# Second layer's conditioning sums on TensorE in four column groups in place of VectorE, and chunk loads in another order

## The chip, the cores and the metric

The kernel runs on one core of one Trainium2 chip. The metric is the device time of one execution in microseconds (us). The runs of the kernel before gave 3208.06, 3206.6 and 3201.66 us, with a median of 3206.6.

## The reference

Two layers of a decoder trunk, 512 tokens of 1024 channels, all in float32. Each layer takes six rows of 1024 numbers (shift, scale and gate of two halves) from the conditioning vector `c`, and uses them around a token mixer and an expert layer:

```python
c_act = jax.nn.silu(c)
for l in range(DEPTH):
    mod = c_act @ w_ada[l] + b_ada[l]
    sh1, sc1, g1, sh2, sc2, g2 = jnp.split(mod, 6, axis=-1)
    h = rms_norm(x, norm1_gain[l]) * (1.0 + sc1[:, None]) + sh1[:, None]
    ...
    y = token_mixer(h, w_in[l], w_out[l], ...)
    x = x + g1[:, None] * y
    h = rms_norm(x, norm2_gain[l]) * (1.0 + sc2[:, None]) + sh2[:, None]
    x = x + g2[:, None] * peer_ffn(h, peer_wq[l], peer_subkeys[l], peer_u[l], peer_v[l])
```

The token mixer runs sliding-window attention, a diagonal state-space model and a latent attention beside each other and projects them. The expert layer `peer_ffn` picks for each token 128 of 16384 experts (8 heads, the best 16 of 128 x 128 key pairs each), gathers their rows of `peer_u` and `peer_v`, and sums. The product `c_act @ w_ada[l]` is what the change is about, for the second layer's first five rows: 1024 x 5120 numbers of weights, 20 MB, for one vector.

## The kernel before, in words

**Tiles and stages.** 512 tokens are four tiles of 128 per layer, so there are eight tiles. For a tile, a background program runs in steps: first norm and transposes, the eight chunks of the input projection (line 836) with the state-space scans beside them, attention by heads (steps 19 to 31), the output projection (L1004), second norm, the eight query chunks (L1051) with a score each (L1036), and the routing of the heads on VectorE. A foreground program works on pairs of gathered expert rows: GpSimd gathers rows of 8 KB per token (1 MB a gather) into eight ring slots (L686), VectorE makes dot products (L2010), ScalarE the gates, TensorE the weighted sum (L1094), which gives the ring slot back. Each engine's program interleaves background steps of the next tile with the pairs of this one; the steps at which that happens are written by hand (`at(j, step)`, `yield`). For tile 0 there is no foreground: everything up to the first pair is the prologue, some 240 us, of which this change is a part.

**The second layer's conditioning.** The first layer's rows are made in the prologue by TensorE from chunks of `w_ada` that come in `WB` and `WF`, in matmuls of 32 output columns in four column groups (`ada_dot`, L722, and `first_columns`, L700). For the second layer, 20 chunks of 1 MB (`p_ahead`) are loaded ahead, into four of the ring's slots, which the gathers don't use yet. `chunks_ahead` (L513) on SyncE's queue asks for them; a chunk past the fourth first waits until the slot's old chunk has been summed (`ahead_acc`). Two chunks hold all 1024 input channels for 512 columns, a half row; ten half rows are the five rows. `sum_ahead` on VectorE (L1625, L1628) sums a half row in eight instructions of 128x512, one for each group of 128 channels, each multiplied by a column of `CC` (the conditioning vector); the running sum lies in `XM` or `H2`. The 80 instructions are dealt out over the prologue by `add_ahead(j, count)`: 8 ahead of the first rotation, 8 ahead of the second, 32 in the attention loop, 11 after it, 5 in the output projection, and 16 between the second norm and the routing. `reduce_ahead` (L751, L755) on TensorE then sums the 128 partitions of a row by a column of ones, and adds the bias; ScalarE stores the result (`keep_ahead`).

**The order of the work.** The queues are in order. SyncE's queue asks for all weights, in the order that its program is written in; a load that waits holds up all behind it. GpSimd's first gather waits for the last half row (`ahead_acc` of 10) and for the first head's indices. TensorE's first pair comes behind the eighth score, in the order of its program.

## Time and profile before

| What | Value |
| --- | --- |
| median of three runs | 3206.6 us |
| the three runs | 3201.66 to 3208.06 us |
| span of the profiled execution, from its first to its last instruction | 3215.4 us |
| busy share of the span: TensorE, VectorE, ScalarE, GpSimd | 73%, 73%, 47%, 36% |
| mean granted TensorE clock, as a share of 2.4 GHz | 0.85 |
| bytes moved | 1303.66 MB, 405 GB/s over the span |

For the profiled execution the profile gives the span alone. It is 8.8 us above the median of the runs, which were taken without it. How to read it: a row of the stretches gives the busy time of each engine and the granted clock (1.00 is 2.4 GHz, 0.50 is 1.2 GHz) with the share of time in which the DMA engines moved packets. The chain of waits gives, in order of time, the work that ended last, each piece followed back to what released it; "issue" in it is time for which nothing that the profile shows was waited for. In a timeline the brackets hold the idle time of that engine before the instruction, and what ended it. A float32 matmul of the program appears as two instructions, so x16 in the trace are eight of the program.

### The profile page before, as it was taken

To read this page: it belongs to the slowest core of one execution; us is meant where nothing else is said; L and a number is where in the kernel's file an instruction comes from. 1 tells how busy PE (TensorE), PEld (TensorE's weight loads), DVE (VectorE), ACT (ScalarE), POOL (GpSimd) and SP (SyncE) were. 2 spreads that over 40 slices of the span, in tenths; PEclk is the share of its full clock that TensorE was granted. 3 is DMA by queue.
4 is the path that set the end of the run, shared out by engine and by line. 5 is a ranking of instruction groups with operands and counts; after the bars stand their busy time and mean duration, and the time that the engine had idled before them with its cause. 6 is when DMAs were issued, how large, how long until landed. Compare 5 with 4: busy or idle time off the path is not lost.

```text
span 3215.4 us, 45279 instructions
## 1 busy us (share of the span) xinstructions
PE 2361.4 (73%) x15268; PEld 1207.0 (38%) x15268; DVE 2331.9 (73%) x6338; ACT 1513.5 (47%) x4895; POOL 1165.1 (36%) x1029
## 2 busy tenths in 40 slices
PE   7776678677876878857787777877787687876565
PEld 5373335333452434514243333534345243441111
DVE  6587856778668778777767785687866877688554
ACT  2325454445535455454544545444553545544443
POOL 0004333344333334333434333334333334434443
PEclk8788889888898899879798787988899799987777
DMA  9879999999999999999999999999999999999997
GB/s 359 358 280 397 412 407 408 415 417 411 420 410 420 417 415 406 419 419 419 410 410 419 418 418 392 407 420 420 406 414 414 421 420 417 403 419 414 422 421 326
DMA packets 204318, 1303.66 MB, mean 405 GB/s; under 512 B 26541, under 2 KB 42125, under 8 KB 52534
## 3 DMA queue, kind: packets, MB, share of 16 engines
q0 software_dynamic: 147456, 1073.81, 81.0%
q1 hardware_dynamic: 55910, 226.31, 17.7%
q8 instruction: 121, 1.98, 0.2%
q14 instruction: 111, 0.91, 0.1%
q10 hardware_dynamic: 720, 0.66, 0.1%
HBM read 1295.81 MB, written 7.16 MB: 405 GB/s over the span
## 4 chain that ended last, share of the span: by engine, by line
DMA 39%; PE 29%; DVE 16%; ACT 8%; issue 5%; POOL 3%; SPq 0%; ACTq 0%; POOLq 0%; DVEq 0%
DMA ringbuf<-in_p_uv,IDX 35%; PE PS L1094 13%; DVE ringbuf L2010 8%; PE PS L1004 3%; POOL ringbuf L686 3%; PE PS L1051 3%; PE PS L836 3%; DMA WB<-in_p_wi 2%; ACT v_th L1459 2%; ACT v_w L1468 2%; ACT DIAG L1475 2%; DMA WB<-in_p_ada 1%; PE PS L913 1%; PE PS L722 1%; ACT v_sq L1456 1%
## 5 line engine op out<-in xcount | busy, mean ns | idle before, releaser
L686 POOL DMA_INDIRECT ringbuf<-in_p_uv,IDX x1024 | 1164.8, 1137 | 2022.9 <-PE PS L1094 1649.2
L1094 PE MATMUL PS<-ringbuf,DIAG 64*64 64x512 f32 x8192 | 1243.3, 732 | 619.3 <-ACT DIAG L1475 580.4
L2010 DVE SCALAR_TENSOR_TENSOR ringbuf<-ringbuf,H 128x1024 f32<-128x1024 f32 x1024 | 1238.0, 1222 | 573.9 <-DMA ringbuf<-in_p_uv,IDX 564.9
L1094 PEld LDWEIGHTS PS<-ringbuf,DIAG 64*64 64x64 f32 x8192 | 305.1, 154 | 1260.4 <-ACT DIAG L1475 795.5
L1456 ACT ACTIVATE v_sq<-v_y 128x2 f32<-128x2 f32 x512 | 104.2, 203 | 1283.5 <-DVE ringbuf L2010 1260.1
L1459 ACT ACTIVATE v_th<-v_sq,v_y 128x1 f32<-128x1 f32 x1024 | 340.5, 380 | 17.1
L1468 ACT ACTIVATE v_w<-v_th,v_g 128x1 f32<-128x1 f32 x800 | 265.9, 379 | 38.2 <-ACT v_th L1459 1.1
L1051 PEld LDWEIGHTS PS<-HT,WB 128*128 128x128 f32 x1920 | 253.6, 213 | 53.9 <-issue 53.9
L1051 PE MATMUL PS<-HT,WB 128*128 128x128 f32 x1920 | 269.7, 300 | 0.8 <-ACT HT L1382 0.8
L1475 ACT ACTIVATE DIAG<-fold,v_w 128x64 f32<-128x64 f32 x800 | 234.6, 340 | 13.0
L836 PE MATMUL PS<-WB,HT 128*128 128x256 f32 (+2 forms) x816 | 177.9, 374 | 37.9 <-DMA WB<-in_p_wi 37.9
L836 PEld LDWEIGHTS PS<-WB,HT 128*128 128x128 f32 x816 | 147.0, 198 | 97.1 <-DMA WB<-in_p_wi 58.8
L1036 PE MATMUL PS<-SKT,QP 128*128 128x128 f32 x256 | 55.1, 345 | 106.2 <-ACT QP L1404 100.5
L1811 DVE CUSTOM_DVE_ANT_0 PB<-PS,BM 128x128 f32<-128x128 f32 (+3 forms) x96 | 47.1, 491 | 109.5 <-PE PS L913 102.6
L1004 PE MATMUL PS<-KEEP,HT 128*128 128x256 f32 x512 | 120.7, 390 | 2.0 <-ACT HT L1368 2.0
L1004 PEld LDWEIGHTS PS<-KEEP,HT 128*128 128x128 f32 x512 | 96.8, 194 | 42.3 <-issue 30.0
L1036 PEld LDWEIGHTS PS<-SKT,QP 128*128 128x128 f32 x256 | 41.0, 228 | 134.4 <-ACT QP L1404 106.0
L2010 DVE DVE_READ_ACCUMULATOR ringbuf<-ringbuf,H 128x1 f32 x1024 | 84.5, 83 | 0.0
L1888 DVE MAX8 T<-SC 128x8 f32<-128x128 f32 x224 | 65.2, 291 | 20.8 <-ACT SC L1388 16.9
L1468 ACT ACTIVATE v_w<-v_th,v_y 128x1 f32<-128x1 f32 x224 | 74.5, 379 | 11.0 <-ACT v_th L1459 0.7
L2015 DVE TENSOR_TENSOR v_g<-v_y,GATE 128x2 f32<-128x2 f32 x400 | 64.4, 161 | 13.9
L1340 ACT ACTIVATE PB<-PB,NMX 128x128 f32<-128x128 f32 (+3 forms) x96 | 53.1, 553 | 35.6 <-DVE NMX L1811 34.3
(325 smaller groups left out, 2496.9 us busy)
## 6 DMA issues: line engine op xcount, KB each, us to landing
WB<-in_p_wq SPq DMA_DIRECT2D x60, 1024.0 KB
WB<-in_p_wi SPq DMA_DIRECT2D x37, 1024.0 KB
ringbuf<-in_p_ahead SPq DMA_DIRECT2D x20, 1024.0 KB, 8.1
WB<-in_p_ada SPq DMA_DIRECT2D x16, 1024.0 KB
ringbuf<-in_p_uv,IDX POOLq DMA_INDIRECT x1024
WF<-in_p_ada SPq DMA_DIRECT2D x12, 1024.0 KB, 11.6
WB<-in_p_wi SPq DMA_DIRECT2D x14, 768.0 KB
KEEP<-in_p_wo SPq DMA_DIRECT2D x8, 1024.0 KB, 16.8
```

Source lines behind the costliest of these rows:

```text
L686: pool.indirect_dma_start(out=ring[n % RING], out_offset=None, in_=table, in_offset=bass.IndirectOffsetOnAxis(ap=IDX[:, k % 2, s:s + 1], a ...
L836: last = pe.matmul(PS[:, 4 + i % 2, 0:w], HT[:, k, :], weights(n)[:, k * w:(k + 1) * w], start=(k == 0), stop=(k == KD - 1))
L1004: last = pe.matmul(PS[:, 6 + i % 2, 0:WIDE], HT[:, k, :], wt[:, k * WIDE:(k + 1) * WIDE], start=(k == 0), stop=(k == KD - 1))
L1036: last = pe.matmul(PS[:, 6 + i % 2, h * P:(h + 1) * P], QP[:, i % 2, h * P:(h + 1) * P], SKT[:, m % 2, h * P:(h + 1) * P], start=True, sto ...
L1051: last = pe.matmul(PS[:, 4 + i % 2, h * P:(h + 1) * P], weights(n)[:, k * WIDE + h * P:k * WIDE + (h + 1) * P], HT[:, k, :], start=(k == 0 ...
L1094: mm = pe.matmul(PS[half:half + HALF, 2 * c + r, :], DIAG[r * HALF:(r + 1) * HALF, (n + q) % DIAGS, :], row[r * HALF:(r + 1) * HALF, D + c ...
L1456: act.activation(SQY[:, b, :], Y[:, b, :], ACT.Square, scale=GELU_S / GELU_T).then_inc(squared, 1)
L1459: th = link.mark(act.activation(TH[:, b, q:q + 1], SQY[:, b, q:q + 1], ACT.Tanh, scale=Y[:, b, q:q + 1], bias=Y[:, b, q:q + 1]))
L1468: w = link.mark(act.activation(W[:, b, q:q + 1], TH[:, b, q:q + 1], ACT.Identity, scale=y[:, b, q:q + 1], bias=y[:, b, q:q + 1]))
L1475: act.activation(DIAG[:, n % DIAGS, :], fold[:, :] if plain else DIAG[:, n % DIAGS, :], ACT.Copy, scale=W[:, b, q:q + 1]).then_inc(diag_in, 1)
L1888: step(dve.max(tops[:, part], values))
L2010: dve.scalar_tensor_tensor(row, row, GELU_T, H2[:, k % 2, :], ALU.mult, ALU.mult, accum_out=Y[:, b, q:q + 1]).then_inc(dotted, 1)
```

## The change

VectorE's sums go. In their place TensorE makes a half row by eight matmuls (`half_row_ahead`), in four column groups of 32: each multiplies a column of `CC`, repeated over 32 output columns, with 512 columns of a chunk. Four groups run beside each other, so that a PSUM bank then holds four partial sums, each on 32 partitions alike. VectorE (half rows 0 to 5) or ScalarE (6 to 9) copies the bank to where the sums lay (`keep_half`); `reduce_ahead` picks one partition of each group by a column of `SEL`, so the constant `ONE` goes. A slot is free as soon as TensorE has read both its chunks, and SyncE's waits on `ahead_acc` now wait for TensorE. The places of the half rows in TensorE's program are written out; the loads are asked for at other places.

```diff
         def sp_program(sp):
...
                 if j == 0:
                     sp.wait_ge(skew_in, 16)
-                    chunks_ahead(2)
+                    chunks_ahead(4)
...
                 if j == 0:
+                    chunks_ahead(2)
                     for i, c in enumerate(late[early:]):
                         chunk(c)
-                        if i in (1, 3, 5, 7):
+                        if i in (1, 3):
                             chunks_ahead(2)
                     keep(0)
...
                     keys(0, 1)
+                    chunks_ahead(2)
                     for i in range(2, 8):
                         chunk(("wq", 0, i))
                         if i == 3:
-                            chunks_ahead(4)
+                            chunks_ahead(2)
...
+            def half_row_ahead(g):
+                if g == 0:
+                    pe.wait_ge(bias_copied, 2)
+                elif 2 <= g < 6:
+                    pe.wait_ge(ahead_kept, g - 1)
+                for k in range(KD):
+                    m = 2 * g + k // 4
+                    if k % 4 == 0:
+                        pe.wait_ge(ahead_in[m % AHEAD_SLOTS], 16 * (m // AHEAD_SLOTS + 1))
+                    s = 32 * (k % 4)
+                    last = pe.matmul(PS[s:s + 32, ahead_bank(g), :], CC[:, k:k + 1].to_broadcast([P, 32]),
+                                     ahead_chunk(m)[:, k % 4 * 2 * WIDE:(k % 4 + 1) * 2 * WIDE],
+                                     start=(k < 4), stop=(4 <= k), skip_group_check=True)
+                last.then_inc(ahead_acc, 1)
...
                 yield START[j] + 4
+                if j == 0:
+                    half_row_ahead(0)
...
                 yield at(j, 12)
+                if j == 0:
+                    half_row_ahead(1)
...
                 yield at(j, 13)
+                if j == 0:
+                    half_row_ahead(2)
...
                 outputs(1)
+                if j == 0:
+                    half_row_ahead(3)
...
                         logits(i)
+                    if j == 0 and i in (3, 6):
+                        half_row_ahead(i // 3 + 3)
...
                     spread_row(1, 2)
+                    half_row_ahead(6)
...
                 yield at(j, 41)
                 if j == 0:
+                    half_row_ahead(7)
+                    half_row_ahead(8)
                     reduce_ahead(3)
...
+                    if j == 0 and i == 2:
+                        half_row_ahead(9)
...
+            def keep_half(g):
+                act.wait_ge(ahead_acc, g + 1)
+                if g % 2 == 0:
+                    act.wait_ge(ahead_mm, g // 2 - 1)
+                act.activation(ahead_sums(g // 2)[:, g % 2 * 2 * WIDE:(g % 2 + 1) * 2 * WIDE], PS[:, ahead_bank(g), :],
+                               ACT.Copy).then_inc(ahead_kept, 1)
```

TensorE around the first outputs of tile 0 (L824, now L843: state-space outputs, out of `ZB`; L850, now L873: transposes of the projection), before:

```order
L836 MATMUL PS<-WF,HT 128x192 x16
L824 MATMUL PS<-ZB_102,CW 32x128 x4
L824 MATMUL PS<-ZB_99,CW 32x128 x4
L824 MATMUL PS<-ZB_103,CW 32x128 x4
L824 MATMUL PS<-ZB_101,CW 32x128 x4
L850 MATMUL PS<-CPK,PRJ 128x128 x3
```

and with the change:

```order
L855 MATMUL PS<-WF,HT 128x192 x16
L755 MATMUL PS<-ringbuf,CC 32x512 x8
L843 MATMUL PS<-ZB_101,CW 32x128 x4
L843 MATMUL PS<-ZB_98,CW 32x128 x4
L843 MATMUL PS<-ZB_102,CW 32x128 x4
L843 MATMUL PS<-ZB_100,CW 32x128 x4
L755 MATMUL PS<-ringbuf,CC 32x512 x8
L873 MATMUL PS<-CPK,PRJ 128x128 x3
```

Two half rows (L755, out of the ring) now stand one before and one behind the outputs, ahead of the transposes.

TensorE from the spreading of rows (L766, now L783) through the output projection (L1004, now L1032) to the first query chunks (L1051, now L1081) and scores (L1036, now L1066), before:

```order
L766 MATMUL PS<-ROWS,CPK 128x256 x8
L984 MATMUL PS<-CPK,H_53 128x128 x8
L1004 MATMUL PS<-KEEP,HT 128x256 x32
L766 MATMUL PS<-ROWS,CPK 128x256 x4
L751 MATMUL PS<-H_53,ONE 32x256 x4
L755 MATMUL PS<-ADB,CPK 32x256 x4
L1023 MATMUL PS<-CPK,H_53 128x128 x8
L1051 MATMUL PS<-HT,WB 128x128 x16
```

and with the change:

```order
L783 MATMUL PS<-ROWS,CPK 128x256 x8
L755 MATMUL PS<-ringbuf,CC 32x512 x8
L1012 MATMUL PS<-CPK,H_53 128x128 x8
L1032 MATMUL PS<-KEEP,HT 128x256 x32
L783 MATMUL PS<-ROWS,CPK 128x256 x4
L755 MATMUL PS<-ringbuf,CC 32x512 x16
L768 MATMUL PS<-H_53,SEL 32x256 x4
L772 MATMUL PS<-ADB,CPK 32x256 x4
L1053 MATMUL PS<-CPK,H_53 128x128 x8
L1081 MATMUL PS<-HT,WB 128x128 x16
```

Half row 6 stands between the spread rows and the transposes of the mixed heads, half rows 7 and 8 between the last spread row and the reduction, ahead of the transposes of the second norm (L1023, now L1053).

SyncE from the last loads ahead of the attention loop to the first query weights, before (BM are bias bands, KEEP the output projection, SKT the keys):

```order
L513 DMA ringbuf<-in_p_ahead 128x2048 x2
L626 DMA BM_109<-skew 128x128 x7
L493 DMA WF<-in_p_ada 128x2048 x2
L513 DMA ringbuf<-in_p_ahead 128x2048 x2
L493 DMA WB<-in_p_ada 128x2048 x2
L513 DMA ringbuf<-in_p_ahead 128x2048 x2
L493 DMA WF<-in_p_ada 128x2048 x2
L513 DMA ringbuf<-in_p_ahead 128x2048 x2
L493 DMA WF<-in_p_ada 128x2048 x2
L513 DMA ringbuf<-in_p_ahead 128x2048 x2
```

and with the change:

```order
L515 DMA ringbuf<-in_p_ahead 128x2048 x4
L628 DMA BM_108<-skew 128x128 x7
L515 DMA ringbuf<-in_p_ahead 128x2048 x2
L495 DMA WF<-in_p_ada 128x2048 x2
L515 DMA ringbuf<-in_p_ahead 128x2048 x2
L495 DMA WB<-in_p_ada 128x2048 x2
L515 DMA ringbuf<-in_p_ahead 128x2048 x2
L495 DMA WF<-in_p_ada 128x2048 x4
L501 DMA KEEP<-in_p_wo 128x2048 x4
L495 DMA WB<-in_p_wq 128x2048 x2
```

Four conditioning chunks in place of two are asked for ahead of the bands, two more directly behind them, and the last four now one pair ahead of the third query chunk and one behind the fourth.

## Rows read from the trace of the kernel before

**Rows 1.** Busy time in stretches; columns: stretch, length, engines, granted clock, DMA share, GB/s.
```profile
200.00:250.00 50.00, 39.33 (x306) 31.68 (x304) 42.12 (x173) 15.90 (x55) 11.90 (x13) 0.86 0.84 323
...
500.00:1000.00 500.00, 377.22 (x2521) 205.66 (x2513) 369.35 (x1030) 235.34 (x764) 192.78 (x168) 0.88 1.01 413
...
2000.00:3000.00 1000.00, 741.74 (x4843) 379.16 (x4842) 752.79 (x2066) 487.05 (x1583) 392.17 (x347) 0.87 1.01 415
...
240.00:248.00 8.00, 6.16 (x40) 2.10 (x44) 5.61 (x17) 6.38 (x24) 2.72 (x3) 0.72 0.54 185
```
**Rows 2.** Chain of waits, first 262 us; columns: start, length, what.
```profile
157.62 6.09 PE PS L766 x16
...
166.61 14.07 PE PS L1004 x64
...
190.46 6.76 PE PS L1051 x32
...
198.38 7.15 PE PS L1051 x64
...
233.00 3.83 issue
...
240.72 5.53 PE PS L1094 x32
```
**Rows 3.** Groups of VectorE instructions, first 240 us: busy, mean ns | idle before.
```profile
L1628 DVE SCALAR_TENSOR_TENSOR XM<-ringbuf,CC,XM 128x512 f32<-128x512 f32 x42 | 31.6, 751 | 1.7
L1628 DVE SCALAR_TENSOR_TENSOR H<-ringbuf,CC,H 128x512 f32<-128x512 f32 x28 | 21.0, 751 | 1.0
...
L1661 DVE TENSOR_TENSOR ZB<-PS,CS 128x512 f32<-128x512 f32 x2 | 1.4, 692 | 2.0 <-PE PS L815 2.0
```
**Rows 4.** Timeline of VectorE at the start of the routing.
```profile
194.06 5.54 DVE L1628 SCALAR_TENSOR_TENSOR XM<-ringbuf,CC,XM 128x512 f32<-128x512 f32 x7
199.52 0.29 DVE L1888 MAX8 T<-SC 128x8 f32<-128x128 f32 x1
```
**Rows 5.** Chain of waits: column-group matmuls in the attention loop, and a row's reduction.
```profile
110.30 1.87 PE PS L722 x16
...
116.12 1.87 PE PS L722 x16
...
120.41 0.64 PE PS L739 x2
121.05 1.00 PE PS L722 x16
...
125.02 1.00 PE PS L722 x16
...
220.45 0.94 PE PS L751 x8
221.39 1.01 PE PS L755 x8
```
**Rows 6.** Timeline of TensorE: instructions behind its waits (in brackets).
```profile
43.85 6.68 PE L793 MATMUL PS<-HT,WF 128*128 128x128 f32 x32 [3.28 <-DMA WF<-in_p_wi]
...
79.50 0.55 PE L850 MATMUL PS<-CPK,PRJ 128*128 128x128 f32 x3 [2.33 <-ACT PRJ L1276]
...
97.78 1.49 PE L879 MATMUL PS<-CPK,QM 128*96 128x128 f32 x6 [7.39 <-DVE KC L1752]
...
187.71 1.97 PE L1023 MATMUL PS<-CPK,H 128*128 128x128 f32 x8 [4.18 <-DVE H L1870]
```
**Rows 7.** SyncE's loads of two chunks at 77 us: timeline, then DMA issues with landing.
```profile
76.98 1.40 SPq L513 DMA_DIRECT2D ringbuf<-in_p_ahead  x2
...
ringbuf<-in_p_ahead SPq DMA_DIRECT2D x2, 1024.0 KB, 17.3
```
**Rows 8.** Stretch of the first layer's first column matmuls (L700, four column groups); columns as in Rows 1.
```profile
24.00:28.00 4.00, 4.00 (x32) 2.22 (x24) 3.86 (x5) 1.40 (x5) 0.00 (x0) 0.50 1.03 386
```
**Rows 9.** Timeline of GpSimd: the first gather.
```profile
210.19 1.08 POOL L686 DMA_INDIRECT ringbuf<-in_p_uv,IDX  x1 [209.35 <-DVE IDX L1962]
```

More of the change, by code:

```diff
@@ L312, in build @@
         ring = [ringbuf[:, b, :] for b in range(RING)]
-        ONE = place("ONE", [P, 8])
         base = top
@@ L398, in build @@
         ahead_in = [sem(f"ahead_in{b}") for b in range(AHEAD_SLOTS)]
-        ahead_step, ahead_acc, ahead_mm, ahead_ev, ahead_gain, ng_in, one_set = (
-            sem(f"ah_{s}") for s in ("step", "acc", "mm", "ev", "gain", "ng_in", "one_set"))
+        ahead_acc, ahead_kept, ahead_mm, ahead_ev, ahead_gain, ng_in = (
+            sem(f"ah_{s}") for s in ("acc", "kept", "mm", "ev", "gain", "ng_in"))
         rows_mm, g1_ev, pick_in = sem("rows_mm"), sem("g1_ev"), sem("pick_in")
@@ L446, in ahead_sums, with ahead_bank @@
             return (XM, H2)[r % 2][:, 1, :]
+        def ahead_bank(g):
+            return (3, 2, 3, 2, 3, 2, 5, 4, 7, 1)[g]
         def ahead_stored(eng):
@@ L750, in reduce_ahead @@
                 for q in range(4):
-                    last = pe.matmul(PS[32 * q:32 * q + 32, AHEAD_BANKS[r], 0:WIDE], ONE[:, 0:1].to_broadcast([P, 32]),
+                    last = pe.matmul(PS[32 * q:32 * q + 32, AHEAD_BANKS[r], 0:WIDE], SEL[:, 0:1].to_broadcast([P, 32]),
                                      ahead_sums(r)[:, q * WIDE:(q + 1) * WIDE], start=True, stop=(AHEAD[r] < 2), skip_group_check=True)
@@ L1373, in tile @@
                 act.activation(mixed(j).rearrange("p (b c) -> p b c", b=2), spread, ACT.Copy).then_inc(g1_ev, 1)
+                if j == 0:
+                    keep_half(6)
                 yield at(j, 39)
@@ L1378, in tile @@
                 if j == 0:
+                    keep_half(7)
+                    keep_half(8)
                     keep_ahead(3)
@@ L1408, in tile @@
                         score_ev(0)
+                    if j == 0 and i == 4:
+                        keep_half(9)
                     if j == 0 and i == 6:
@@ L1610, in setup, with keep_half @@
                 link(dve.tensor_tensor(BBS[:, 1, :, :], BBS[:, 1, :, :], BT[:, :, :], ALU.add), k_dve)
-            def sum_ahead():
-                made = 0
-                for g in range(AHEAD_CHUNKS // 2):
-                    r = g // 2
-                    total = ahead_sums(r)[:, g % 2 * 2 * WIDE:(g % 2 + 1) * 2 * WIDE]
-                    if g % 2 == 0 and r >= 2:
-                        dve.wait_ge(ahead_mm, r - 1)
-                    for k in range(KD):
-                        m = 2 * g + k // 4
-                        if k % 4 == 0:
-                            dve.wait_ge(ahead_in[m % AHEAD_SLOTS], 16 * (m // AHEAD_SLOTS + 1))
-                        w = ahead_chunk(m)[:, k % 4 * 2 * WIDE:(k % 4 + 1) * 2 * WIDE]
-                        if k == 0:
-                            ins = dve.tensor_scalar(total, w, CC[:, k:k + 1], None, ALU.mult)
-                        else:
-                            dve.wait_ge(ahead_step, made)
-                            ins = dve.scalar_tensor_tensor(total, w, CC[:, k:k + 1], total, ALU.mult, ALU.add)
-                        if k < KD - 1:
-                            ins.then_inc(ahead_step, 1)
-                            made += 1
-                        else:
-                            ins.then_inc(ahead_acc, 1)
-                        yield
-            def add_ahead(j, count):
-                if j == 0:
-                    for _ in range(count):
-                        next(ahead_sum, None)
+            def keep_half(g):
+                dve.wait_ge(ahead_acc, g + 1)
+                if g % 2 == 0 and g >= 4:
+                    dve.wait_ge(ahead_mm, g // 2 - 1)
+                dve.tensor_copy(ahead_sums(g // 2)[:, g % 2 * 2 * WIDE:(g % 2 + 1) * 2 * WIDE],
+                                PS[:, ahead_bank(g), :]).then_inc(ahead_kept, 1)
             def norm1(j):
@@ L1691, in products @@
                     link(dve.tensor_tensor(CAR[:, 1, 4 * h:4 * h + 4], p2[:, :, P - 1], p3[:, :, P - 1], ALU.add), carried)
-                add_ahead(j, KD)
+                if j == 0:
+                    keep_half(0)
                 for _ in rotate(0):
@@ L1718, in tile @@
                 products(1)
+                if j == 0:
+                    keep_half(1)
+                    keep_half(2)
                 yield at(j, 16)
@@ L1760, in tile @@
                 if j == 0:
+                    keep_half(3)
                     dve.wait_ge(ng_in, 64)
@@ L1819, in tile @@
                         next(late, None)
-                    if i < 8:
-                        add_ahead(j, KD // 4 if i == 7 else KD // 2)
+                    if j == 0 and i in (3, 6):
+                        keep_half(i // 3 + 3)
                 yield at(j, 32)
```

10 lines of the change are left out of this document (1 added, 9 removed).

## The prediction

> **What bounds the kernel now.** I read the stretches first, then the chain of waits, then the engines one by one over the first 260 us. In the stretches [rows 1] the DMA share is 1.01 from 500 to 1000 us and from 2000 to 3000 us: there the 16 DMA engines have no free time, and the bytes that the gathers and weights move don't change. Before that the share is 0.84 (200 to 250), and 0.54 in 240 to 248, the last hole. So the whole change can only move the moment at which the permanent load begins, and each microsecond by which it moves is one microsecond of the time. This moment is set by the first pair's matmuls on TensorE at 240.72 [rows 2], since the gathers after the first eight wait for ring rows that those matmuls give back.
>
> What leads to 240.72 is TensorE's work: the chain of waits [rows 2] runs through L1004 (14.07), L1051 (6.76, 7.15) and then a wait of 3.83 before the last score. VectorE's sums do not stand in it. They are 70 instructions of 751 ns, 31.6 + 21.0 = 52.6 us, and ten slightly shorter first ones [rows 3], and each stands where VectorE would have waited for TensorE. The clearest place is the last one: VectorE ends its last sum at 199.60 and begins routing at 199.52 [rows 4]; the scores that it needs come from the score matmuls between L1051's first part and its second, which starts at 198.38 [rows 2], and one copy. So the sums hold routing back by less than 199.52 - 198.38 = 1.1 us.
>
> **The change, part by part.** Removed from VectorE: 52.6 us and the ten first sums. I price this gain at 1.1 us at most on the first gather, which is issued at 210.19 when routing's IDX is done [rows 9], and at nothing on the first pair, whose chain is TensorE's. The sums' cover was TensorE's own work, and that gets longer.
>
> Added to TensorE: ten half rows. One is eight matmuls of 512 columns, in four column groups; L722 is eight of 256 columns in the same form, at 1.00 us at the full clock and 1.87 at half [rows 5]. A half row is thus 2.0 or 3.7 us, all ten 20 to 37 us. Added to VectorE and ScalarE: six and four copies of 128x512 out of PSUM. The nearest row is L1661, 692 ns [rows 3]; they stand where both engines wait, and in none of the ten places is another instruction of the chain late because of 0.7 us. I put them at nothing; without that cover they would be 10 x 0.7 = 7 us.
>
> Half row by half row, against the waits of TensorE [rows 6]:
> - *Half row 0*, ahead of L793: TensorE waits there 3.28 us for a weight chunk, at half clock. 3.7 - 3.3 = +0.4.
> - *Half rows 1 and 2*, around the first output matmuls, ahead of L850: a wait of 2.33, at full clock. 2 x 2.0 - 2.3 = +1.7; +3.4 if the second runs at half clock.
> - *Half row 3* stands where TensorE waits 7.39 us ahead of L879, but it needs the chunks that are asked for at 76.98 and landed 17.3 us later [rows 7]. SyncE now asks 1.3 us later, as it waits for half row 1 first; the second chunk is there at 95.5 to 96.3. Then half of a half row (1.9, cold) and the reduction L751 and L755 (0.94 + 1.01 [rows 5]), which now stand behind it: 100.1 at the latest, against 97.78. That is +2.3. It does not add to the 0.4 + 1.7 before it, since those also end in this wait: the larger counts, **+2.3** (0.8 to 3.8).
> - *Half rows 4 and 5*, in the attention loop, where TensorE goes from one instruction to the next: all of it counts. The loop runs at half clock at 110 to 118 and at full from 121 [rows 5]. One at each level: **+5.7** (4.0 to 7.4).
> - *Half row 6*, between the spreading of two rows and the transposes: no wait there. **+2.0** (to 3.7).
> - *Half rows 7 and 8* stand in the wait of 4.18 ahead of L1023 [rows 6]: 4.0 against 4.18, **0**. If the clock falls meanwhile, 7.4 - 4.2 = +3.2. If the filled wait keeps the clock up, L1051 takes 7.15 / 2 = 3.6 in place of 6.76 [rows 2] and L1023 half of its 1.97: -4.1.
> - *Half row 9*, in the query loop: +2.0 on TensorE, but a wait of 3.83 for the last keys follows [rows 2], which is longer. I take **0** (to 2.0), as the row of the wait is the nearer one.
>
> Chunk loads: SyncE now stands at four places in front of a half row on TensorE, not of a sum. Queued behind it are conditioning chunks and query weights. The latest case is query chunk 4, behind the last two conditioning chunks: it is asked for when half row 7 ends, 2.0 us ahead of L1023, and wanted after four chunks of L1051 and half row 9: 2.0 + 2.8 (187.71 to 190.46) + 6.76 + 7.15 + 3.6 + 2.0 = some 24 us later [rows 2, 6]; the slow landing above took 17.3. Nothing is late.
>
> TensorE changes between whole-array and four-group matmuls 20 times more. The row shows L739 ending at 120.41 + 0.64 = 121.05 and L722 starting at 121.05 [rows 5]: no gap, so I add nothing. The Trainium skill, TensorEngine Tiling, section Key Properties, says that changing the tiling mode drains the engine; by that the sum would be higher by 20 drains, whose length it doesn't give and which this trace does not show.
>
> Sum: 2.3 + 5.7 + 2.0 + 0 + 0 = **+10.0 us**. The ends: 0.8 + 4.0 + 2.0 - 4.1 + 0 = +2.7, and 3.8 + 7.4 + 3.7 + 3.2 + 2.0 = +20.1. The profiled execution has a span of 3215.4 us, 8.8 above the median of the runs shown, 3206.6 (3201.66 to 3208.06); I add the difference to the median: **3216.6 us**. A measurement of this kernel tells about 0.2%, 6.4 us, from no change.
>
> **The rivals.**
> *The clock pays half of it back (same).* Half rows 7 and 8 keep TensorE busy to L1023, so that the clock does not fall there, and the others cost full-clock prices: the low end, +2.7, 3209.3 us. For it: the clock is down at 190.46 only after the wait of 4.18. Against it: TensorE was busy for all of 24 to 28 us, with matmuls of exactly this form, and was granted 0.50 [rows 8].
>
> *The clock stays up everywhere (faster).* The half rows fill the waits ahead of L793 and in the attention loop as well, and the upper level holds from the first tile on. Then L793 takes 3.3 less than its 6.68 [rows 6]; three turns of the attention loop take 125.02 - 121.05 = 3.97, not 116.12 - 110.30 = 5.82 [rows 5], 5.6 less; L766's 16 take 2.6 less than 6.09, as L1004's 64 of the same columns take 14.07 [rows 2]; and L1023 and L1051 4.1 less: 15.6 against 0.8 + 4.0 + 2.0 paid, -8.8, 3197.8 us. It decides from the point at which 6.8 + 6.4 = 13.2 us is saved. The same row [rows 8] speaks against it. Beside this: the Trainium skill, TensorE: Matmul & The Clock Gate, section on HAM oscillation, states that idle gaps between bursts bring the clock down and steady activity lifts it; by that rule filling gaps with matmuls is this rival or the one before.
>
> *The transfers come late (slower).* SyncE's waits on TensorE put chunks 6 to 9 further back, and TensorE stands still at half row 3, with everything behind it in its queue, for 5 us more: +15, 3221.6. For it: the DMA share stays near 1 until that place and the landing took 17.3 [rows 7]. Against it: only two chunks more stand in that queue, behind those that half row 3 needs.
>
> That the change doesn't do what it says I see no sign of: the order shows the ten groups on TensorE and no sum left on VectorE.
>
> **How the numbers follow.** Forecast 0.47 (slower, save for 0.07 in which it ends within 6.4 us), clock pays half 0.31 (same), clock stays up 0.12 (0.10 faster, 0.02 same), late transfers 0.10 (slower). Slower 0.50, same 0.40, faster 0.10. The range reaches from between the faster rival and the low end to the high end less the part of it in which everything goes wrong at once: 3202 to 3225.
>
> **What would show it.** Right: VectorE's L1628 gone from the prologue and L1051 still the chain; the first pair's matmuls at about 250 instead of 240.72; DMA share 1.01 from then on; half rows in the attention loop at 2.0 to 3.7 us with no wait taken away beside them. Each step is wrong if its place shows another delay: L879 not at about 100, L1023 not some 10 us later than now, the first gather not at about 219. The whole is wrong if the first pair comes at 240 or before, or if the end does not move with the first pair.

## The result, and the profile after

The changed kernel took 3212.4 us (median of 22 runs, 3204.35 to 3219.26), the kernel before 3205.32 us (22 runs, 3197.78 to 3218.52). The ratio is 1.0018, with a 95% interval of 1.0009 to 1.0026: 5.8 us slower (2.9 to 8.3; the two medians are 7.1 apart), just inside the 0.2% that I had said a measurement can tell from no change. The forecast was +10 us, the range 3202 to 3225.

The profile of the changed kernel seems to say the opposite. Stretches, columns as in [rows 1]:

```profile
0.00:50.00 50.00, 36.51 (x241) 20.22 (x242) 19.85 (x65) 17.15 (x41) 0.20 (x4) 1.00 0.94 363
50.00:100.00 50.00, 39.56 (x293) 28.17 (x292) 33.52 (x94) 11.83 (x30) 0.00 (x0) 0.93 1.02 389
...
150.00:200.00 50.00, 44.21 (x301) 34.28 (x293) 16.88 (x72) 13.35 (x34) 0.00 (x0) 0.97 0.65 255
200.00:230.00 30.00, 25.62 (x213) 22.73 (x212) 25.32 (x113) 5.21 (x16) 7.79 (x8) 0.94 0.93 361
230.00:250.00 20.00, 11.49 (x68) 3.94 (x68) 13.50 (x33) 11.15 (x41) 7.68 (x8) 0.74 0.80 313
```

and the chain of waits from the first query chunk to the first pair (L1081 was L1051, L1066 was L1036, L1126 was L1094; L755 is a half row):

```profile
187.46 3.82 PE PS L1081 x32
...
192.45 7.15 PE PS L1081 x64
...
200.04 1.85 PE PS L755 x16
201.90 3.77 PE PS L1081 x32
...
214.14 1.18 issue
215.32 0.68 PE PS L1066 x4
...
217.13 5.41 PE PS L1081 x32
...
228.02 3.12 issue
...
235.54 6.47 PE PS L1126 x32
```

The first pair starts at 235.54, 5.2 us earlier than the 240.72 of [rows 2]; the span is 3209.3 and not 3215.4. The reason is the profile ahead of the prediction: it is of an execution some 10 us above the median of its kernel, so a second profile of before was taken (experiment 1), and the changed kernel is compared with that one. In it the first pair starts at 227.44. This table sets the moments of both beside each other, from the timelines of TensorE and GpSimd (us; the last column is the kernel of experiment 8):

| Start of | before, first profile | before, second | changed | half rows in waits |
| --- | --- | --- | --- | --- |
| key transposes (L879, now L904) | 97.78 | 96.50 | 95.66 | 93.35 |
| row spread after the attention loop (L766, now L783) | 157.62 | 149.92 | 154.11 | 148.83 |
| second norm's transposes (L1023, now L1053) | 187.71 | 179.82 | 185.54 | 178.74 |
| first score (L1036, now L1066) | 197.67 | 189.30 | 191.74 | 184.95 |
| first gather | 210.19 | 202.32 | 203.59 | 196.80 |
| first pair (L1094, now L1126) | 240.72 | 227.44 | 235.54 | 223.07 |

Against the second profile the change costs 1.3 us on the first gather and 8.1 on the first pair. The bytes moved in the first 300 us say what that is worth between these two profiles: 350 GB/s in place of 361 over 300 us are 3.3 MB less, an estimate of 8.0 us at the 415 GB/s of [rows 1].

### The profile page after: what moved, and what is told of

Read it like the earlier page. It is cut to its first block, busy times and chain, and to the rows that moved or that the text cites. A ratio compares the mean times of both kernels' runs of the same rounds, so it can differ in the third digit from the quotient of the medians.

```text
span 3209.3 us, 45525 instructions
## 1 busy us (share of the span) xinstructions
PE 2352.2 (73%) x15428; PEld 1199.6 (37%) x15428; DVE 2282.2 (71%) x6264; ACT 1515.3 (47%) x4899; POOL 1154.3 (36%) x1028
## 4 chain that ended last, share of the span: by engine, by line
DMA 43%; PE 26%; DVE 16%; ACT 8%; issue 4%; POOL 3%; SPq 0%; ACTq 0%; POOLq 0%; DVEq 0%
DMA ringbuf<-in_p_uv,IDX 37%; PE PS L1126 12%; DVE ringbuf L2033 8%; PE PS L1032 3%; POOL ringbuf L689 3%; DMA WB<-in_p_wi 3%; PE PS L855 3%; ACT v_th L1504 2%; PE PS L1081 2%; ACT v_w L1513 2%; ACT DIAG L1520 2%; PE PS L938 1%; PE PS L725 1%; ACT v_sq L1501 1%; DMA skew<-toep 1%
## 5 line engine op out<-in xcount | busy, mean ns | idle before, releaser
L1126 PE MATMUL PS<-ringbuf,DIAG 64*64 64x512 f32 x8192 | 1227.5, 724 | 627.8 <-ACT DIAG L1520 592.9
L1126 PEld LDWEIGHTS PS<-ringbuf,DIAG 64*64 64x64 f32 x8192 | 301.9, 152 | 1258.5 <-ACT DIAG L1520 804.7
L1081 PEld LDWEIGHTS PS<-HT,WB 128*128 128x128 f32 x1920 | 249.1, 210 | 53.9 <-issue 53.9
L1081 PE MATMUL PS<-HT,WB 128*128 128x128 f32 x1920 | 266.1, 298 | 0.8 <-ACT HT L1425 0.8
L1066 PE MATMUL PS<-SKT,QP 128*128 128x128 f32 x256 | 51.3, 330 | 101.2 <-ACT QP L1447 96.5
L1032 PE MATMUL PS<-KEEP,HT 128*128 128x256 f32 x512 | 122.9, 396 | 2.0 <-ACT HT L1407 2.0
L1032 PEld LDWEIGHTS PS<-KEEP,HT 128*128 128x128 f32 x512 | 98.5, 197 | 42.9 <-issue 30.1
L1066 PEld LDWEIGHTS PS<-SKT,QP 128*128 128x128 f32 x256 | 38.3, 215 | 130.7 <-ACT QP L1447 102.1
L1520 ACT ACTIVATE DIAG<-DIAG,v_w 128x64 f32<-128x64 f32 x224 | 65.7, 340 | 3.6
```

The source lines that it names most:

```text
L1032: last = pe.matmul(PS[:, 6 + i % 2, 0:WIDE], HT[:, k, :], wt[:, k * WIDE:(k + 1) * WIDE], start=(k == 0), stop=(k == KD - 1))
L1066: last = pe.matmul(PS[:, 6 + i % 2, h * P:(h + 1) * P], QP[:, i % 2, h * P:(h + 1) * P], SKT[:, m % 2, h * P:(h + 1) * P], start=True, sto ...
L1081: last = pe.matmul(PS[:, 4 + i % 2, h * P:(h + 1) * P], weights(n)[:, k * WIDE + h * P:k * WIDE + (h + 1) * P], HT[:, k, :], start=(k == 0 ...
L1126: mm = pe.matmul(PS[half:half + HALF, 2 * c + r, :], DIAG[r * HALF:(r + 1) * HALF, (n + q) % DIAGS, :], row[r * HALF:(r + 1) * HALF, D + c ...
L1520: act.activation(DIAG[:, n % DIAGS, :], fold[:, :] if plain else DIAG[:, n % DIAGS, :], ACT.Copy, scale=W[:, b, q:q + 1]).then_inc(diag_in, 1)
```

## The experiments

Moments are read against the second profile of before, or against the first of the changed kernel where an experiment starts from that one. Each ratio is against runs of the kernel before that were taken beside it.

**1. The kernel before once more.** No edit.

> The kernel before once more, unchanged. The changed kernel is 0.18% slower, some 6 us, yet in its profile the first pair's matmuls start at 235.54 us, 5.2 us earlier than in the profile of before (240.72), with a granted clock of 0.97 and 0.95 in the first two stretches of 100 us, not 0.78 and 0.81. Theory A (the forecast's mechanism, at full-clock prices): the profile of before was an unusual execution. Usually the clock is up in the prologue of before too, and its first pair starts 7 to 10 us ahead of 235.5, at 226 to 229; the span is about 3203. Theory B (the prologue is really shorter, the rest longer): the first pair is at 240 to 241 again with a clock near 0.8, and the time from the first gather to the last is about 2965 us, 12 less than the 2977 of the profile of before and of the changed kernel. Against itself the ratio is 1.000 within 0.001.

Ratio 1.0004 (0.9994 to 1.0015), span of the profiled execution 3204.3 us. Stretches:

```profile
0.00:50.00 50.00, 33.00 (x208) 20.02 (x208) 22.12 (x68) 16.51 (x40) 0.31 (x5) 1.00 0.94 362
...
150.00:200.00 50.00, 42.21 (x247) 37.17 (x248) 40.03 (x107) 10.72 (x29) 0.00 (x0) 0.86 0.69 271
200.00:230.00 30.00, 22.79 (x191) 19.71 (x193) 27.77 (x117) 8.42 (x27) 7.92 (x8) 0.86 0.98 390
230.00:250.00 20.00, 12.47 (x72) 2.70 (x64) 15.75 (x42) 10.33 (x37) 8.57 (x8) 0.69 1.01 421
```

and its chain of waits ahead of and behind the first gathers:

```profile
185.74 0.41 DVE XM L1625
186.18 0.76 DVE XM L1628
...
190.97 0.75 DVE XM L1628
...
202.32 1.08 POOL ringbuf L686
...
211.30 24.94 DMA ringbuf<-in_p_uv,IDX
```

Theory A holds: the granted clock is 1.00 in the first 50 us, the first pair comes at 227.44. This chain is another one than in [rows 2]. From the first gather on the DMA engines are busy (0.98, then 1.01): the ring slots come back (the ninth gather is issued at 231.39) before the first eight gathers are through. So here the permanent load begins with the first gather, and VectorE's last sums stand ahead of it: routing starts at 191.64, when they end, though the first score started at 189.30 (experiment 4 has what that costs). In the changed kernel the share is 0.93 and then 0.80: the ninth gather waits until 239.49, and the DMA engines stand empty for part of that time. This hole is where the changed kernel loses against it. The ninth gather, here and in the changed kernel, from the timelines of GpSimd:

```profile
231.39 0.94 POOL L686 DMA_INDIRECT ringbuf<-in_p_uv,IDX  x1 [19.02 <-PE PS L1094]
...
239.49 0.94 POOL L689 DMA_INDIRECT ringbuf<-in_p_uv,IDX  x1 [24.57 <-PE PS L1126]
```

**2. The changed kernel once more.** No edit; a single execution.

> The changed kernel once more, unchanged, for a second profile. Theory A: first pair at 235 to 236 with a clock above 0.9 in the first 200 us. Theory B: the same, and a time from the first gather to the last of 2977. A third possibility is that the clock of the prologue varies from execution to execution in both kernels: then it may be 240 to 250 here, with a clock near 0.8.

3219.13 us, first gather at 208.03, first pair at 240.45: the clock of the prologue varies between executions of this kernel too, though at another place. It was 1.00 in the first 50 us in both of its profiles, but 0.86 here from 150 to 200 us and 0.97 in the first; the row spread after the attention loop took 6.00 us here and 3.69 there. The distance from the first gather to the first pair is 32.4 us, as in the changed kernel's first profile (31.95). In the second profile of before it is 25.1, in the first, with the clock down, 30.5: so profiles alone don't tell what part of it the change made, and experiments 7 and 10 were needed for that.

**3. The second four matmuls of each half row cut short.** They have 64 of 512 columns.

```diff
+                    n = 2 * WIDE if k < 4 else 64
-                    last = pe.matmul(PS[s:s + 32, ahead_bank(g), :], ...
+                    last = pe.matmul(PS[s:s + 32, ahead_bank(g), 0:n], ...
```

> The changed kernel with the second four matmuls of each half row cut to 64 of their 512 columns (so the sums lack most of the second 512 input channels; the copies, loads and waits stay). A half row should cost 1.1 in place of 2.0 us on TensorE. Theory A: of the forecast's 10 us the part on the path is halved, so the first pair comes 4 to 5 us earlier than in the changed kernel, and the time is 1.000 to 1.001 of before. Theory B: what TensorE does in the prologue is not what is paid, so the time stays at 1.0015 to 1.002 of before, or rises if less filling lets the clock fall.

Ratio 1.0018 (1.0009 to 1.0027): a miss for theory A. The half row in the query loop took 1.11 us in place of 1.85, and the first pair came at 233.17, 2.4 us earlier; but the first score came at 191.73, where it had been. What the shorter half rows saved ahead of it was lost again at a lower clock: the row spread after the loop took 5.38 us in place of 3.69, the first query chunk 5.45 in place of 3.82. So what a half row costs can't be read from its own length. One execution was profiled, and its clock in the first 50 us was 0.73, not 1.00.

**4. VectorE's sums left out of the kernel before.** Of each half row only the first and the last of the eight instructions remain.

```diff
-                        else:
+                        elif k < KD - 1:
+                            yield
+                            continue
+                        else:
```

> The kernel before with 60 of VectorE's 70 accumulating sums left out (only the first and the last channel group of each half row are summed; loads and waits stay): 45 us less on VectorE. Theory A and the forecast: the sums lie beside TensorE's path; at most 1.1 us earlier first gather, first pair unmoved, ratio 0.9995 to 1.000. Rival: the sums hold the path up in places (copies on VectorE between the attention's matmuls, SyncE's loads that wait for sums); then the first pair comes 2 to 6 us earlier and the ratio is 0.998 to 0.9995.

Ratio 1.0007 (0.9995 to 1.0018): no gain. The first gather came 3.1 us earlier (199.22), but 1.9 of them are TensorE's: the first score started at 187.38, not at 189.30, and of that 1.4 us were there before the first sum began (45.27 against 46.64). The first score and the first gather, in the second profile of before:

```profile
189.30 0.71 PE L1036 MATMUL PS<-SKT,QP 128*128 128x128 f32 x4 [0.47 <-ACT QP L1404]
202.32 1.08 POOL L686 DMA_INDIRECT ringbuf<-in_p_uv,IDX  x1 [201.47 <-DVE IDX L1962]
```

and here:

```profile
187.38 0.71 PE L1036 MATMUL PS<-SKT,QP 128*128 128x128 f32 x4 [0.47 <-ACT QP L1404]
199.22 1.08 POOL L686 DMA_INDIRECT ringbuf<-in_p_uv,IDX  x1 [198.38 <-DVE IDX L1965]
```

From one to the other it is 13.02 us with the sums and 11.84 without them. So the sums held routing back by 1.2 us, close to the forecast's bound of 1.1. The ninth gather was issued at 230.60, only 0.8 us earlier. Taking the sums off VectorE moves the first gather and hardly the return of the ring; nothing of it can be seen in the time.

**5. Half rows 4 and 5 given back to VectorE in the attention loop.** The changed kernel with `sum_ahead` for these two; their row is reduced over one partition of each of the four groups, not over all 128.

```diff
...
-                    if j == 0 and i in (3, 6):
-                        half_row_ahead(i // 3 + 3)
...
+                    if i in (0, 1, 4, 5):
+                        add_ahead(j, KD // 2)
...
```

> The changed kernel with half rows 4 and 5 alone given back to VectorE in the attention loop. Theory A: first gather about 198, first pair about 230, 5.8 us earlier than in the changed kernel; 0.9995 to 1.0005 of before. Rival B: the loop takes as long as in the changed kernel and the time stays at 1.001 to 1.002.

Ratio 1.0018 (1.0006 to 1.0030): another miss. The loop ended 3.5 us earlier (150.61 against 154.11). The timeline of TensorE shows where they went; L791 is the row spread, L1087 the first query chunk, L1072 the first and the fifth score:

```profile
150.61 5.38 PE L791 MATMUL PS<-ROWS,CPK 128*128 128x256 f32 x16 [0.34 <-ACT ROWS L1194]
...
185.60 5.38 PE L1087 MATMUL PS<-HT,WB 128*128 128x128 f32 x32 [0.83 <-ACT HT L1431]
191.46 0.71 PE L1072 MATMUL PS<-SKT,QP 128*128 128x128 f32 x4 [0.47 <-ACT QP L1453]
...
215.43 0.68 PE L1072 MATMUL PS<-SKT,QP 128*128 128x128 f32 x4 [2.00 <-issue]
```

The row spread took 5.38 us where the changed kernel's first profile has 3.69, the first query chunk 5.38 and not 3.81 (granted clocks of 0.68 and 0.69 here, 1.00 there). The first score came at 191.46, 0.3 us earlier, the first pair at 236.56, not at the 230 of theory A. So in these two profiles the two half rows of the forecast's largest term, 5.7 us, cost next to nothing at the first score, and the ratio, the same as the change's, shows nothing of them coming back in the time. That the clock was down because the half rows were gone from the loop is not shown: the changed kernel had them in experiment 2, and its row spread took 6.00 us.

**6. Filling the wait ahead of the second norm's transposes in the kernel before.** Sixteen matmuls in four column groups, results unused.

```diff
+                    for k in range(2 * KD):
+                        s = 32 * (k % 4)
+                        pe.matmul(PS[s:s + 32, 4, :], CC[:, k % KD:k % KD + 1].to_broadcast([P, 32]), KEEP[:, 0, 0:512],
+                                  start=(k < 4), stop=(2 * KD - 4 <= k), skip_group_check=True)
                     reduce_ahead(3)
```

> The kernel before with sixteen idle matmuls of the half rows' form (two half rows' worth, results unused) in TensorE's wait ahead of the second norm's transposes; nothing else changed. If filling this wait keeps the clock up, L1023 takes 1.1 in place of 2.0 us and the first query chunk 3.8 in place of 6.3, so the first score and the first pair come some 3 us earlier (from 227.4 to 224 to 225); the first gather stays, since VectorE's last sums end at 191.7 and hold routing; 0.999 to 1.000 of before. If the clock falls there for another reason, the first query chunk still takes 6 us or more and the time is 1.000 to 1.001.

Ratio 0.9992 (0.9981 to 1.0003). L1023's transposes took 1.09 in place of 1.97 us and the first query chunk 5.44 in place of 6.27: from the transposes to the first score it is 7.83 us (191.02 - 183.19), not 9.48 (189.30 - 179.82). In the changed kernel, where half rows 7 and 8 fill the same wait, it is 6.20. So filling this wait gives 1.7 to 3.3 us at this place. The Trainium skill, TensorE: Matmul & The Clock Gate, section on HAM oscillation, has idle gaps between bursts bring the clock down and work without such gaps keep it up; these three numbers agree with it. In the time the gain is not clear of the noise, and the first pair came at 228.93, not at the 224 to 225 expected: this execution was 3.2 us late already at the row spread (153.13 against 149.92), well ahead of the filled wait.

**7. Half row 9 cut short, alone.** Its eight matmuls have 64 of 512 columns.

```diff
+                    n = 2 * WIDE if g < 9 else 64
-                    last = pe.matmul(PS[s:s + 32, ahead_bank(g), :], ...
+                    last = pe.matmul(PS[s:s + 32, ahead_bank(g), 0:n], ...
```

> The changed kernel with the eight matmuls of half row 9 cut to 64 of 512 columns (the last 448 columns of that half row are not computed). The forecast had half row 9 hidden by the wait for the last keys: then the first pair stays at 235 to 236. Theory A: the wait for the last keys is itself behind the queue of TensorE (each key load waits for an earlier score), so the first pair comes 1.7 to 4 us earlier, the first gather unmoved; 1.0005 to 1.0015 of before.

Ratio 1.0002 (0.9992 to 1.0012; the medians are 2.6 us apart): without this one piece no loss clear of the noise is left. The first gather stayed (202.94), the first pair came at 230.54, 5.0 us earlier, for some 1.5 us of matmuls left out; both go further than theory A had them. The timelines of SyncE's queue and TensorE show the rest. The changed kernel, with the load of the fifth head's keys, the fifth and sixth score, and the query chunk between them:

```profile
206.15 0.33 SPq L524 DMA_DIRECT2D SKT<-in_p_sk  x1
```
```profile
215.32 0.68 PE L1066 MATMUL PS<-SKT,QP 128*128 128x128 f32 x4 [1.61 <-issue]
...
217.06 5.47 PE L1081 MATMUL PS<-HT,WB 128*128 128x128 f32 x32
223.32 0.68 PE L1066 MATMUL PS<-SKT,QP 128*128 128x128 f32 x4 [0.79 <-ACT QP L1447]
```

and the same with half row 9 cut (L1067 the scores, L1082 the chunk):

```profile
204.02 0.33 SPq L524 DMA_DIRECT2D SKT<-in_p_sk  x1
```
```profile
211.42 0.61 PE L1067 MATMUL PS<-SKT,QP 128*128 128x128 f32 x4
213.09 3.84 PE L1082 MATMUL PS<-HT,WB 128*128 128x128 f32 x32
218.02 0.68 PE L1067 MATMUL PS<-SKT,QP 128*128 128x128 f32 x4 [1.08 <-ACT QP L1448]
```

There are two buffers for keys, so the keys of the fifth head are asked for when the third score is done. In the second profile of before that is at 201.66, ahead of the first gather at 202.32, and they land 2.9 us later. With half row 9 between the second and the third score it is at 206.15, behind the first gather at 203.59, and they land 9.1 us later, at 215.3, when the fifth score starts. The DMA issues of those moments, in the second profile of before:

```profile
SKT<-in_p_sk SPq DMA_DIRECT2D x1, 128.0 KB, 2.9
```

and in the changed kernel:

```profile
SKT<-in_p_sk SPq DMA_DIRECT2D x1, 128.0 KB, 9.1
```

The wait that the profile puts down to "issue" ends with this landing. TensorE stands still for 1.61 us, and the next query chunk takes 5.47 us (granted clock 0.69). With half row 9 cut the load was asked for at 204.02 and took 6.0 us; no wait, and the chunk took 3.84.

Neither that wait nor that clock sets what follows, though. The sixth head's keys do: they are asked for when the fourth score is done and land later still, and when the sixth score is done, the last keys are asked for, on which the eighth score and the first pair wait. In the changed kernel, from the queue and the DMA issues:

```profile
210.16 14.20 SPq L524 DMA_DIRECT2D SKT<-in_p_sk  x3
...
SKT<-in_p_sk SPq DMA_DIRECT2D x1, 128.0 KB, 13.1
```

The first of these three loads takes 13.1 us and lands at 223.26; the sixth score starts at 223.32, though the profile puts its wait down to the query. In the second profile of before the same load, asked for at 205.68, took 8.1 us and landed at 213.78, ahead of the sixth score (214.41). The changed kernel's second profile (experiment 2) separates this from the clock, since the chunk there was granted a clock of 1.00:

```profile
220.83 3.84 PE L1081 MATMUL PS<-HT,WB 128*128 128x128 f32 x32
227.75 0.68 PE L1066 MATMUL PS<-SKT,QP 128*128 128x128 f32 x4 [3.08 <-issue]
```

From the fourth score to the sixth it is 13.80 us in the first profile (209.52 to 223.32) and 13.79 in the second (213.96 to 227.75): what the faster chunk saved, it waited for the keys.

**8. Half rows only where TensorE waits anyway.** 0 to 2 as in the change; 3 to 6 on VectorE in the attention loop; 7 in the wait of 2.03 us ahead of the output projection; 8 and 9 ahead of the second norm's transposes; the chunks are asked for as in the kernel before from the bands on, the last two behind the first keys.

```diff
                 outputs(1)
-                if j == 0:
-                    half_row_ahead(3)
...
-                    if j == 0 and i in (3, 6):
-                        half_row_ahead(i // 3 + 3)
...
-                    half_row_ahead(6)
...
+                if j == 0:
+                    half_row_ahead(7)
                 for i in range(4):
...
-                    half_row_ahead(7)
                     half_row_ahead(8)
+                    half_row_ahead(9)
+                    pe.wait_ge(ahead_kept, 9)
...
-                    if j == 0 and i == 2:
-                        half_row_ahead(9)
```

> Half rows on TensorE only where it waits anyway: 0, 1 and 2 as in the change, 7 in the wait of 2.0 us ahead of the output projection, 8 and 9 in the wait ahead of the second norm's transposes; 3 to 6 on VectorE in the attention loop; chunks asked for accordingly. Theory A (the place counts): nothing waits for chunks ahead of the key transposes any more, so these come at about 93 in place of 95.7; the loop takes what it takes in the kernel before; the first score comes at 185 to 187, the first gather at 196 to 198 (202.3 in the second profile of before), the first pair at 223 to 226 (227.4); 0.997 to 0.9985 of before. Rival (the clock falls at other places instead, as with half rows 4 to 7 on VectorE, where the output projection took 15.7 and the first query chunk 5.4): first score at 188 to 189, 0.9985 to 0.9995.

Ratio 0.9979 (0.9966 to 0.9992), 6.7 us faster than the kernel before: the best version of this study. The four moments came where theory A had them (the first score 0.05 us ahead of its bound). Timeline of TensorE (L763 half rows, L1039 output projection, L1089 query chunk):

```profile
93.35 1.49 PE L912 MATMUL PS<-CPK,QM 128*96 128x128 f32 x6 [7.33 <-DVE KC L1809]
...
155.54 1.92 PE L763 MATMUL PS<-ringbuf,CC 128*32 128x512 f32 x16
157.65 14.05 PE L1039 MATMUL PS<-KEEP,HT 128*128 128x256 f32 x64 [0.18 <-issue]
...
173.35 3.64 PE L763 MATMUL PS<-ringbuf,CC 128*32 128x512 f32 x32
178.74 1.09 PE L1061 MATMUL PS<-CPK,H 128*128 128x128 f32 x8 [0.75 <-DVE H L1927]
180.66 3.81 PE L1089 MATMUL PS<-HT,WB 128*128 128x128 f32 x32 [0.83 <-ACT HT L1429]
```

and its stretches at the start of the gathers:

```profile
200.00:230.00 30.00, 22.52 (x176) 16.53 (x178) 25.31 (x100) 11.91 (x40) 7.70 (x9) 0.83 1.01 411
230.00:250.00 20.00, 10.47 (x64) 2.37 (x56) 17.75 (x52) 9.48 (x34) 9.12 (x9) 0.83 1.02 423
```

The wait ahead of the output projection is 0.18 and not 2.03, that ahead of L1061 is 0.75 and not 4.18, and both are filled with work that had to be done. The first gather is at 196.80, and from there the DMA share is 1.01 without a hole.

**9. Half rows 4 to 7 on VectorE in the attention loop, 8 and 9 ahead of the second norm's transposes.** An earlier form of experiment 8, with half row 3 where the change has it. Rows 2 and 3, which VectorE sums, are here reduced over one partition of each of the four groups, not over all 128.

```diff
...
-                    half_row_ahead(7)
                     half_row_ahead(8)
+                    half_row_ahead(9)
...
```

> Half rows 0 to 3 on TensorE as in the change, 4 to 7 on VectorE in the attention loop (as the kernel before did it there), 8 and 9 on TensorE in the wait ahead of the second norm's transposes; chunks asked for accordingly. Theory A (what counts is the place of the half rows, not TensorE's work as such): against the changed kernel the path loses half rows 4 and 5 with what came beside them (5.8 us between the starts of the loop and its end), half row 6 (1.9) and half row 9 (1.9), and keeps the filled waits. First gather 203.6 - 7.7 = about 196, first pair 235.5 - 9.6 = 226 or somewhat earlier; 0.996 to 0.9985 of before. Rival B (VectorE's sums in the attention loop hold up the loop as much as the half rows do, or the upper clock of the loop came from the half rows): first pair at 230 or later, 1.000 or more.

Ratio 0.9989 (0.9978 to 0.9999), just above what theory A gave. The first pair came at 227.60, not at 226; the first gather at 200.72, not at 196. The loop ended at 149.46, as it should, but then the output projection took 15.74 us and the first query chunk 5.44, as in experiment 5. What lay between this and experiment 8 was the wait ahead of the output projection, and half row 3, which waits for its chunks.

**10. An idle half row in the query loop of the kernel before.** The converse of experiment 7.

```diff
+                    if j == 0 and i == 2:
+                        for k in range(KD):
+                            s = 32 * (k % 4)
+                            pe.matmul(PS[s:s + 32, 1, :], CC[:, k:k + 1].to_broadcast([P, 32]), KEEP[:, 0, 0:512],
+                                      start=(k < 4), stop=(4 <= k), skip_group_check=True)
```

> The kernel before with eight idle matmuls of a half row's form behind the second score, where the change has half row 9; nothing else changed. Forecast: hidden by the wait for the last keys, first pair at 227 to 228, 1.000 of before. Plain addition: 1.9 us, first pair at 229.3, 1.0003 to 1.0006. Theory A (each later key load is asked for when an earlier score ends, so 1.9 us later is behind the first gathers in the DMA engines, and more than 1.9 us is lost): fifth or sixth score waits for its keys, first pair at 231 to 234, first gather unmoved; 1.0005 to 1.0018.

Ratio 1.0013 (1.0001 to 1.0024). The first gather stayed (202.20). The keys of the fifth head were asked for at 203.60, behind it, and took 5.8 us; the fifth score did not wait for them. Those of the sixth were asked for at 207.62 and took 9.9 us, and the sixth score started when they had landed (217.52):

```profile
217.60 0.68 PE L1036 MATMUL PS<-SKT,QP 128*128 128x128 f32 x4 [1.09 <-ACT QP L1409]
```

The first pair came at 231.11, 3.7 us later, for a half row of 1.92, as theory A had it. Nothing of it was hidden by the last wait for keys, which was 4.41 us here and 4.01 without the half row.

## Why the prediction was right, and where it was not

The sign and the range held, and the forecast size (10.0 us, against 5.8 measured) was over by 4; by the 0.2% line the result falls, narrowly, to the case that I gave 0.40 and not to the one at 0.50. The reasons held in part. Term by term, the forecast against the changed kernel's moments less those of the second profile of before:

| Term | Forecast | Measured | From |
| --- | --- | --- | --- |
| half rows 0 to 3 (at the key transposes) | +2.3 | -0.8 | 95.66 - 96.50 |
| half rows 4, 5 (the attention loop) | +5.7 | +5.0 | 154.11 - 149.92, less -0.8 |
| half row 6 (to the second norm) | +2.0 | +1.5 | 185.54 - 179.82, less 4.2 |
| half rows 7, 8 (to the first score) | 0 | -3.3 | 191.74 - 189.30, less 5.7 |
| half row 9 (to the first pair) | 0 | +5.7 | 235.54 - 227.44, less 2.4 |
| sum | +10.0 | +8.1 | 235.54 - 227.44 |

That the sum came near is in part luck: three errors of 3.1, 3.3 and 5.7 us nearly cancel. And each measured row is the difference of two single executions. From the key transposes to the row spread the loop of the kernel before took 53.42 us in the second profile and in experiment 10, 56.22 in experiment 6 and 59.84 in the first profile; the changed kernel's two took 58.45 and 60.04. So the +5.0 lies within what executions of the kernel before differ by, and the largest term of the forecast is not confirmed. The row of half rows 7 and 8 repeats: from the second norm's transposes to the first score it is 9.48 and 9.96 us in the two profiles of before, 6.20 and 6.21 in the two of the changed kernel. The row of half row 9 rests on experiments 7 and 10.

**The step that failed** is half row 9: "a wait of 3.83 for the last keys follows [rows 2], which is longer. I take **0** (to 2.0)". I read the wait at the end of the chain as slack. It is not: the loads of the keys are chained to the scores, so a later score makes every later load later, and a load of 128 KB that comes later behind the first gather took longer: 9.1 us and not 2.9 for the fifth head, 13.1 and not 8.1 for the sixth. Experiments 7 and 10 show it from both sides. +5.7 lay outside the bounds that I had given.

**Half rows 0 to 3**: in these profiles the wrong sign, since I had counted only lengths. Half row 0 did what a rival said: L812 took 3.84 us, not the 5.64 of L793 in the second profile (6.68 in [rows 6]), and L889 2.35 and not 4.23. At the outputs' second half the changed kernel is 3.6 us ahead (83.39 against 87.03). The late chunks then took most of it back, by the mechanism that the prediction had there: half row 3 waited 6.19 and 0.45 us for them; they are the first of four loads asked for at 75.19, which took a median of 17.8 us to landing:

```profile
90.67 1.94 PE L755 MATMUL PS<-ringbuf,CC 128*32 128x512 f32 x8 [6.19 <-DMA ringbuf<-in_p_ahead]
93.06 1.67 PE L755 MATMUL PS<-ringbuf,CC 128*32 128x512 f32 x8 [0.45 <-DMA ringbuf<-in_p_ahead]
```

Where half row 3 is moved away (experiment 8) the key transposes come 2.3 us earlier still. The rival of late transfers was thus true in kind; 15 us more it was not.

**Half rows 4 to 6**: near their sizes as read in this pair of profiles, but in experiment 5 most of this is not a cost at the end: with half rows 4 and 5 gone the loop is 3.5 us shorter, the first score only 0.3 us earlier, and the ratio is unchanged. The prediction took the clock of each place from one profile of before, as if the place had it; the row spread alone took 5.38 or 6.09 us in the two profiles of before, 3.69 or 6.00 in the two of the changed kernel.

**Half rows 7 and 8**: the low end of the range, -4.1, was near; 0 was not. That is the rival in which the clock pays half of it back, and its argument was right at this place: experiment 6 gives 1.7 us of it, the change 3.3.

**What bounds the kernel**: "each microsecond by which [the first pair] moves is one microsecond of the time" is true in the profile that I had, where the DMA share has a hole at 240 to 248 [rows 1]. In the second profile there is none at 200 to 250 us; the first gather sets the start, and the first pair has some slack: the ninth gather is issued at 231.39, while the eighth is moving data until 236.24. That may be why 8.1 us at the first pair gave 5.8 in the time; no run shows this step alone. "VectorE's sums do not stand in it" holds for the first pair, and for the first gather nearly within its bound: without 45 us of the sums routing started 1.2 us earlier behind the first score (experiment 4), where 1.1 was the bound. In the first profile, with 12.52 us from the first score to the first gather, it would be 0.7. It bought nothing that the time shows.

**What would show it wrong** was a first pair at 240 or before. By that test the forecast fell; but the test had an execution's own 13 us in it (240.72 against 227.44).

What stays open: the chunk loads in their new order were not tried alone, and the copies on ScalarE and VectorE (594 to 692 ns each) not either. Why one execution has the clock up from its start, or behind the attention loop, and another not, no run here shows.

## What to carry to other kernels

A wait at the end of a chain is slack only if what ends it doesn't itself hang on the work that is put ahead of it: ask who asked for the transfer, and when. Work that TensorE could do at once in one of its waits cost nothing that the profiles show, and ahead of the second norm's transposes it left the granted clock higher for what followed; half row 3, whose chunks came late, cost some 2 us at the key transposes, in a wait of 7.4. A piece of the same work between two scores cost two to three times its length at the first pair (3.7 us in experiment 10, 5.7 in the change, for 1.9). Before moments of a prologue are compared, take two profiles of each kernel, and ask which stretches repeat.

## What the runs showed of the hardware

The same kernel on the same data was granted a clock of 0.69 in its first 50 us in one execution and 1.00 in another, and its first pair came at 240.72 or 227.44; the changed kernel's two profiles gave 235.54 and 240.45. How long a load of 128 KB took went with its place behind the first of eight gathers of 1 MB: 2.9 us when it was asked for 0.7 us ahead of that gather's issue and 2.5 when 0.5 us behind (experiments 1 and 8), 6.0 and 5.8 at 1.1 and 1.4 us behind (7 and 10), 9.1 at 2.6 and 13.1 at 6.6 (the changed kernel). It is not the place alone: 3.4 us behind it was 8.1 (experiment 1). Eight matmuls of 128x512 in four column groups took 1.85 us at the full clock, where twice the 1.00 of [rows 5] was forecast; where TensorE goes on to other matmuls behind them, the timelines show no gap (the changed kernel's half row 9 starts at 199.97 and takes 1.92 us, the next chunk starts at 201.83).
